# A fused encoder layer: output transposes moved later, keys stored feature-major, two score slots, weights stored two places ahead

## The edit

The output transposes (O) come two segments later, or more; in the head and in the sample tile the probability transposes (T) and values (V) come one later. The waits for q, keys and values ahead of the segments move to the first step that uses them, and the down projection waits for the hidden chunks that it reads. The scores of the first tile of every stream use two slots (halves of one tensor, the columns from 0 on), in place of two tensors in tile 0 alone; the head's projections then have all four banks. There are three buffers of probabilities in place of two. Keys are stored from the key bank that is there, features on the partitions, and the second key projection is gone; the host transposes. VectorE does its attention step before the `ch` segment's own work. The first five weight loads are issued behind the third block of the input, and a unit is stored to the scratch tensor two places earlier in the queue's order.

```diff
@@ attention_steps
     if t < 0:
-        for k in range(36):
-            p = min(last, (k * 27) // 32)
-            at[p] += [(name, k - d) for d, name in ((0, "S"), (2, "T"), (3, "V")) if 0 <= k - d < 32]
-            if k >= 4 and (k - 4) % 8 == 7:
-                at[p].append(("O", (k - 4) // 8))
+        for k in range(37):
+            p = min(last, (k * 27) // 34)
+            if k >= 5 and (k - 5) % 8 == 7:
+                at[p].append(("O", (k - 5) // 8))
+            at[p] += [(name, k - d) for d, name in ((4, "V"), (3, "T"), (0, "S")) if 0 <= k - d < 32]
         return at
     if t + 1 < SAMPLE:
         for k in range(32):
-            p = (k * 23) // 8
+            p = (k * 11) // 4
             for d, name in ((4, "V"), (3, "T"), (0, "S")):
                 at[p + d].append((name, k))
             if k % 8 == 7:
-                at[p + 5].append(("O", k // 8))
+                at[p + 7].append(("O", k // 8))
...
         for k in range(16):
             p = 4 + 4 * k
-            for d, name in ((3, "V"), (2, "T"), (1, "N"), (0, "S")):
-                at[p + d if p + d < len(segs) else last].append((name, k))
+            for d, name in ((4, "V"), (3, "T"), (1, "N"), (0, "S")):
+                at[p + d].append((name, k))
@@ score_pieces
-    cuts = sorted({0, 512 - 128 * s, 512, 640} if g.ti else {512 - 128 * s, 512, 640})
+    if not g.ti:
+        return [(0, 128 * (s + 1), g.half * 512)]
+    cuts = sorted({0, 512 - 128 * s, 512, 640})
@@ buffers
-        pr = [sbt(f"pr{i}", [128, 640], BF16) for i in range(2)]
+        pr = [sbt(f"pr{i}", [128, 640], BF16) for i in range(3)]
...
-        psS = [pst("psS", 1024)[0], psf[2]]
+        psS, _ = pst("psS", 1024)
+        psN = [TT(psS.h, [128, 1024], 512 * i) for i in range(2)]
...
-        def slot(t, k):
-
-            return psS[k % 2 if t == 0 else 0]
+        def slot(g, k):
+
+            return psN[k % 2] if g.prompt and g.ti == 0 else psS
@@ tensor_program
-            c = {"pe": 0, "bank": 0, "banks": 2}
+            c = {"pe": 0, "bank": 0}
...
-                c["bank"] = (b + 1) % c["banks"]
+                c["bank"] = (b + 1) % 4
...
                     if what == "S":
+                        if k == 0:
+                            e.wait_ge(s_q, 8 * g.t + 8)
+                            e.wait_ge(s_kT, 4 * g.t + 4)
...
                     elif what == "V":
+                        if k == 0:
+                            e.wait_ge(s_va, 4 * g.t + g.subs)
...
-                    if nx.storing:
-                        for sub in range(nx.subs):
-                            b = turn((s_st, n_st[t + 1, "k", sub]), "kst", t + 1, sub)
-                            close(tokens(wu, sub, xT0, 0, 8, b), "kst", t + 1, sub)
                     free(t, "k")
...
                     free(t, "v")
-                    e.wait_ge(s_q, 8 * (t + 1) + 8)
-                    e.wait_ge(s_kT, 4 * (t + 1) + 4)
-                    e.wait_ge(s_va, 4 * (t + 1) + nx.subs)
...
                         wu = weights(t, f"w2_{hf}_{kg}")
+                        if hf == 0 and sub == 0:
+                            e.wait_ge(s_hh, 22 * t + k0 + nk)
                         if kg == 0:
-                            if hf == 0 and sub == 0:
-                                e.wait_ge(s_hh, 22 * t + 22)
                             turn((s_x2, 8 * t + g.subs * hf + sub + 1), "w2", t, hf, sub)
...
-                if t < 0:
-                    held[2] = held[3] = (s_ex, 32)
-                    c["banks"] = 4
@@ scalar_program
                     if nx.storing:
-                        for sub in range(nx.subs):
-                            store_copy(t + 1, "k", sub, bank("kst", t + 1, sub))
+                        for m in range(4):
+                            store_copy(t + 1, "k", m, bank("k", t + 1, m), nx.n)
@@ vector_program
                         src = bank("k", t + 1, m)
+                        if nx.storing:
+                            e.wait_ge(s_st, n_st[t + 1, "k", m])
...
                     elif seg[0] == "ch":
+                        steps(t, pos)
                         cb = seg[1]
...
-                    steps(t, pos)
+                    if seg[0] != "ch":
+                        steps(t, pos)
@@ gpsimd_program
-            cast_load(e, 0)
             e.memset(sa[0].ap(0, [[1, 128]]), 0.0).then_inc(s_pset)
...
+            e.wait_ge(d_x[2], 16)
+            for n in range(NS):
+                cast_load(e, n)
             for sub in range(4):
                 root(0, 0, sub)
-                cast_load(e, sub + 1)
@@ sync_program
-                if USE[n] == cast_uses(kind) - 1:
-                    store_unit(n)
+                for m in (0, 1, 2) if n == 0 else (n + 2,):
+                    if m < len(UNITS) and USE[m] == cast_uses(UNITS[m][1]) - 1:
+                        store_unit(m)
...
                 if kind == "k" and nx.storing:
-                    store_kv(t + 1, "k")
+                    store_keys(t + 1)
                 elif kind == "v" and nx.storing:
-                    store_kv(t + 1, "v")
+                    store_values(t + 1)
```

More of the change, by code:

```diff
@@ L153, in attention_steps, with band @@
     return at
+def band(g, k):
+    return (640 if g.ti else 128 * (k // 8 + 1)) if g.prompt else 576
 def score_pieces(g, s):
-    cuts = sorted({0, 512 - 128 * s, 512, 640} if g.ti else {512 - 128 * s, 512, 640})
+    if not g.ti:
+        return [(0, 128 * (s + 1), g.half * 512)]
+    cuts = sorted({0, 512 - 128 * s, 512, 640})
     out = []
@@ L186, in build_program @@
     convo = dout("convo", [128, 64])
-    kp = dout("kp", [PB, KVR, AD])
+    kp = dout("kp", [PB, AD, KVR])
+    kn = dout("kn", [AD, SB * SL])
     vp = dout("vp", [PB, KVR, AD])
@@ L315, in build_program @@
             if g.storing:
-                for which in ("k", "v"):
-                    for sub in range(g.subs):
-                        n_st[g.t, which, sub] = k = k + 1
+                for m in range(4):
+                    n_st[g.t, "k", m] = k = k + 1
+                for sub in range(g.subs):
+                    n_st[g.t, "v", sub] = k = k + 1
         w_here, casts, loads = {}, [0] * NS, [0] * NS
@@ L328, in build_program @@
         for (t, which, sub), k in n_st.items():
-            per_buf[(k - 1) % 4] += 1 if t < SAMPLE else 2
+            per_buf[(k - 1) % 4] += 1 if t < SAMPLE or which == "k" else 2
             st_dma[k] = per_buf[(k - 1) % 4]
-        def slot(t, k):
-            return psS[k % 2 if t == 0 else 0]
+        def slot(g, k):
+            return psN[k % 2] if g.prompt and g.ti == 0 else psS
         def tensor_program(e):
-            c = {"pe": 0, "bank": 0, "banks": 2}
+            c = {"pe": 0, "bank": 0}
             held = {}
@@ L392, in scores @@
             def scores(g, k):
-                ps = slot(g.t, k)
-                open_bank(("S", k % 2 if g.t == 0 else 0), (s_ex, UB[g.t] + k + 1))
+                ps = slot(g, k)
+                for i in [k % 2] if g.prompt and g.ti == 0 else range(2):
+                    open_bank(("S", i), (s_ex, UB[g.t] + k + 1))
                 if g.prompt:
@@ L415, in turn_probabilities @@
                     e.wait_ge(s_p, k + 1)
-                p = pr[k % 2]
+                p = pr[k % 3]
                 if g.prompt:
-                    for j in range(0 if g.ti else 4 - k // 8, 5):
+                    for j in range(band(g, k) // 128):
                         ins = e.transpose(out=psT.ap(j * 128, [[1, 128]]), in_=p.ap(j * 128, [[1, 128]]),
@@ L434, in values @@
                     e.wait_ge(s_pt, UB[g.t] + k + 1)
-                    js = list(range(0 if g.ti else 4 - s, 5))
-                    for j in js:
-                        b = s - 4 + j
+                    nj = band(g, k) // 128
+                    for j in range(nj):
+                        b = s + 1 - nj + j
                         vb = g.half * 4 + b if b >= 0 else (1 - g.half) * 4 + 4 + b
@@ L440, in values @@
                                        rhs=va.ap(vb * 512 + h * 64, [[1, 64]]),
-                                       start=(j == js[0]), stop=(j == 4), skip_group_check=True)
+                                       start=(j == 0), stop=(j == nj - 1), skip_group_check=True)
                 else:
@@ L635, in bank, with store_copy @@
                 return psf[BANK[name]]
-            def store_copy(t, which, sub, src):
-                k = n_st[t, which, sub]
+            def store_copy(t, which, part, src, n):
+                k = n_st[t, which, part]
                 if k > 4:
                     e.wait_ge(d_st[(k - 1) % 4], 16 * st_dma[k - 4])
-                e.activation(out=st[(k - 1) % 4].ap(0, [[1, 512]]), in_=src.ap(0, [[1, 512]]),
+                e.activation(out=st[(k - 1) % 4].ap(0, [[1, n]]), in_=src.ap(0, [[1, n]]),
                              func=AF.Copy).then_inc(s_st)
@@ L648, in steps @@
                         e.wait_ge(s_mx, UB[g.t] + k + 1 if g.prompt else UB[g.t] + 2 * k + 2)
```

(46 more changed lines are left out.)

## The program it belongs to

```python
def band_attend(q, k, v, q_pos, k_pos, rel_bias):
    s = jnp.einsum('bqhd,bkhd->bhqk', q, k) * (HEAD_DIM ** -0.5)
    rel = q_pos[:, None] - k_pos[None, :]
    bias = rel_bias[:, jnp.clip(rel, -MAX_REL, MAX_REL) + MAX_REL]
    qc = q_pos // CHUNK          # CHUNK = 64
    kc = k_pos // CHUNK
    allowed = (k_pos >= 0) & (kc <= qc) & (kc >= qc - 8)
    p = jax.nn.softmax(jnp.where(allowed, s + bias, NEG_INF), axis=-1)
    return jnp.einsum('bhqk,bkhd->bqhd', p, v)

def mixer(xn, ...):              # D_MODEL 1024, 8 heads of 64, conv width 512
    cb, cc, ch, q, k, v, ga, gb = jnp.split(xn @ w_in, splits, axis=-1)
    cv, conv_state = causal_conv(cc * ch, conv_prefix, w_conv)
    ya = (cb * cv) @ w_conv_out
    o, new_k, new_v = attn_fn(heads(q), heads(k), heads(v))
    yb = o @ w_attn_out
    return (sigmoid(ga) * ya + sigmoid(gb) * yb) @ w_out, conv_state, new_k, new_v

x = x + mixer(rmsnorm(x, g_mix))
x = x + (silu(h @ w1) * (h @ w3)) @ w2      # h = rmsnorm(x, g_ffn), width 2816
y = rmsnorm(x, g_final)
```

## Where the time went without the edit

| | |
|---|---|
| median of 3 runs | 4226.99 us (4226.64 to 4228.08) |
| profiled execution | 4230.45 us |
| its span on the slowest core | 4228.9 us (4217.7 to 4228.9 over the cores) |
| PE busy | 3996.2 us (94%) |
| DVE busy | 1887.0 us (45%) |
| ACT busy | 1626.6 us (38%) |
| POOL busy | 385.8 us (9%) |
| chain that ended last | PE 87%, DVE 4%, issue 3%, ACT 2%, DMA 2% |
| mean granted TensorE clock | 0.987 to 0.989 of full speed |

### Profiler output for the unedited kernel

One profiled execution on the slowest core, in us unless ns is written; L12 is line 12 of the kernel. 1 busy time (PEld: TensorE's weight loads), 2 busy tenths in 40 slices (PEclk: granted clock), 3 DMA queues, 4 the chain that ended last, 5 costly groups with the idle time before them and its releaser, 6 DMA issues.

```text
span 4228.9 us, 71906 instructions; the slowest of 8 cores (4217.7 to 4228.9 us)
## 1 busy us (share of the span) xinstructions
PE 3996.2 (94%) x23928; PEld 2008.2 (47%) x23928; DVE 1887.0 (45%) x3404; ACT 1626.6 (38%) x3087; POOL 385.8 (9%) x610
## 2 busy tenths in 40 slices
PE   5899899999999999999999999999999999999888
PEld 2444344444445444444444444454444444445445
DVE  2444444444444444444354444444444454444443
ACT  3344234342333434343243434334243434434221
POOL 1111101001010101001010100101010010101000
PEclk9899999999999999999999999999999999999999
DMA  8698767564453536445463634535353443535647
GB/s 172 131 172 192 187 162 219 160 195 161 145 194 130 195 133 202 141 142 192 144 199 125 205 134 156 179 127 197 141 200 136 161 164 132 188 135 185 166 131 236
DMA packets 122429, 704.64 MB, mean 167 GB/s; under 512 B 13536, under 2 KB 18656, under 8 KB 62048
## 3 DMA queue, kind: packets, MB, share of 16 engines
q1 hardware_dynamic: 108528, 625.33, 43.6%
q0 software_dynamic: 13296, 67.38, 10.1%
q10 hardware_dynamic: 256, 7.34, 0.6%
HBM read 691.31 MB, written 83.39 MB: 183 GB/s over the span
## 4 chain that ended last, share of the span: by engine, by line
PE 87%; DVE 4%; issue 3%; ACT 2%; DMA 2%; POOL 0%; SPq 0%; DVEq 0%; ACTq 0%; POOLq 0%
PE psd L373 55%; PE psd L380 23%; PE psT L419 3%; PE psS L399 3%; PE psO L439 2%; DMA wsc<-wring 1%; PE psd L388 1%; ACT pr L658 1%; DMA xbuf<-xp 1%; DVE psS L779 1%; DVE arena L923 0%; ACT junk L620 0%; PE psT L462 0%; DVE on L845 0%; DMA wring<-wsc 0%
## 5 line engine op out<-in xcount | busy, mean ns | idle before, releaser
L373 PE MATMUL psd<-xT,wring 128*128 128x512 bf16 (+1 forms) x10880 | 2435.9, 376 | 30.6 <-DVE va L904 23.5
L373 PEld LDWEIGHTS psd<-xT,wring 128*128 128x128 bf16 x10880 | 1022.0, 98 | 1100.5 <-issue 73.8
L380 PE MATMUL psd<-wring,arena 128*128 128x512 bf16 x2904 | 670.3, 379 | 11.1 <-DVE arena L923 11.1
L658 ACT ACTIVATE pr<-psS,nmx 128x640 bf16<-128x640 f32 (+5 forms) x512 | 375.9, 734 | 559.9 <-DVE nmx L779 373.7
L919 DVE SCALAR_TENSOR_TENSOR sa<-sa,psd 128x512 f32<-128x512 f32 (+1 forms) x374 | 251.1, 671 | 645.7 <-ACT sa L727 644.6
L666 ACT ACTIVATE pT<-psT 128x640 bf16<-128x640 bf16 (+4 forms) x512 | 325.6, 636 | 522.9 <-PE psT L419 490.6
L779 DVE CUSTOM_DVE_ANT_1 psS<-psS,bias 128x640 f32<-128x640 f32 x336 | 278.2, 828 | 437.7 <-PE psS L399 437.5
L727 ACT ACTIVATE sa<-psd 128x512 f32<-128x512 f32 (+1 forms) x374 | 217.8, 582 | 540.9 <-PE psd L373 441.2
L380 PEld LDWEIGHTS psd<-wring,arena 128*128 128x128 bf16 x2904 | 267.6, 98 | 291.1 <-issue 13.6
L380 PE MATMUL psd<-wring,xT 128*128 128x512 bf16 x1728 | 387.5, 382 | 3.2 <-POOL xT L1020 1.6
L1010 POOL TENSOR_SCALAR vae<-var 128x1 f32<-128x1 f32 x198 | 60.3, 305 | 2920.0 <-ACT junk L620 2919.1
(11 more groups left out here) (89 smaller groups left out, 2601.5 us busy)
## 6 DMA issues: line engine op xcount, KB each, us to landing
wring<-wsc SPq DMA_DIRECT2D x390, 1024.0 KB, 5.0
wring<-wsc SPq DMA_DIRECT2D x91, 768.0 KB, 4.4
wring<-wt POOLq DMA_DIRECT2D x52, 1024.0 KB, 11.6
xbuf<-xp SPq DMA_DIRECT2D x64, 512.0 KB, 9.4
yp<-xbuf SPq DMA_DIRECT2D x64, 512.0 KB, 8.4
xst<-xp SPq DMA_DIRECT2D x60, 512.0 KB, 10.0
wsc<-wring SPq DMA_DIRECT2D x26, 1024.0 KB, 10.4
wring<-wt POOLq DMA_DIRECT2D x11, 768.0 KB, 9.2
```

What stands on the lines that cost most here:

```text
L373: ins = e.matmul(psf[b].ap(0, [[1, g.n]]), lhsT=wu(k0 + kc, c0, 128), rhs=rhs.ap(kc * 512, [[1, g.n]]), start=(kc == 0), stop=(kc == nk - 1))
L380: ins = e.matmul(psf[b].ap(0, [[1, 512]]), lhsT=lhs.ap((k0 + kc) * 512 + sub * 128, [[1, 128]]), rhs=wu(kc, 0, 512), start=(first and kc = ...
L658: e.activation(out=pr[k % 2].ap(c0, [[1, w]]), in_=slot(g.t, k).ap(c0, [[1, w]]), func=AF.Exp, scale=-1.0, bias=nmx.ap(k % 2, [[1, 1]]), a ...
```

## A guess before measuring

The prediction took TensorE to bound the kernel (busy 3996 of 4228.9 us). Matmuls removed 32, waits 81 and head 20, less 5 of new costs, gave 128 us off 4227: 4099 us, range 4074 to 4125.

## On the chip

The kernel now needs 4.3% less time.

The changed kernel takes 4045.8 us (4044.88 and 4046.76 us) against 4227 us before: ratio 0.957, 95% interval 0.9547 to 0.9593, faster.

The account below looks back on a forecast made before the run.

Parts of the forecast that it names:

- The second key projection is worth 32 us: TensorE's weights-moving matmuls: 144 that only form a token-major copy of the keys go, at 0.224 us each, 32 us.
- Four rows of waits give 81 of their 94 us: TensorE waits: normalised outputs 38 us, values ahead of the first segment 21, sample-tile scaling 13, last hidden chunks 9; together 81.
- a discount that nothing showed: TensorE's four waits counted below their length: 43.4 us as 38, 23.5 as 21, 16.0 as 13, 11.1 as 9.
- The output transposes wait less as they come two segments later, worth 38 us: TensorE's output transposes wait 43.4 us for normalised outputs; coming two or more segments later saves 38.
- The head gives 20 us, and the weight loads keep the rest: Head: four banks, later transposes and input loads not sharing with weights give 20 us; weight loads keep the rest.
- The 5 us of new costs: ScalarE reading the key bank before VectorE in storing tiles, and output transposes sharing a bank with probability transposes: 5 us allowed.

## Afterwards

### Why the prediction was wrong: the direction held, the time fell 28 us below the range

The prediction was 4099 us (4074 to 4125); the kernel takes 4045.8.

**Main cause of the outcome.** TensorE bounds the kernel (87% of the chain before, 94% after), and the change took away waits of TensorE: 221.8 us of them before, 92.7 after. Its busy time fell from 3996.2 to 3939.3 us. Each put back into the changed kernel, four parts cost: the attention schedule of the prompt tiles (pitch, place of the output transposes, VectorE's order) 55.7 us (4101.5 in place of 4045.8), the waits ahead of the segments and of the down projection 44.1, the late stores of weight units 21.4, the weight loads among the input blocks 10.0. The traces add 31.1 us for the second key projection and 16.0 for the waits of the sample tile's transposes; these two were not put back. That sums to 178 of the 181 us, but so near a match is in part luck: two of the parts cost more put back (55.7 and 44.1 us) than their waits took before (43.4 and 34.6), and the head's banks and slots are in none.

**"The second key projection is worth 32 us": right.** 144 matmuls left, and their group's busy time fell from 387.5 to 356.4 us.

**"Four rows of waits give 81 of their 94 us": 12 too low, for a discount that nothing showed.** The rows (normalised outputs, values ahead of the segments, the sample tile's scaled probabilities, the last hidden chunks) stood at 43.4, 23.5, 16.0 and 11.1 us and stand at 0.9 and nothing, 93 us less. I had cut each row in case the wait came back elsewhere. It didn't: with the waits for queries, keys, values and hidden chunks put back the kernel took 44.1 us more, even above the two rows' 35 us; in the new schedule the row of the hidden chunks is 18.4 us and not 11.1.

**"The output transposes wait less as they come two segments later, worth 38 us": right in size but for the discount, and not shown in cause.** With the transposes back at five segments behind the scores and all else changed the kernel took 4047.7 us, 1.9 more. With the pitch of the heads back as well, from 11/4 to 23/8 segments, it took 4097.4 us, and TensorE's wait for normalised outputs was 52.8 us. The old pitch put the last values of the third group of heads beside a convolution segment, where VectorE had two passes of 0.8 us and a product to do first; the new one puts them beside a down-projection segment with one 0.69 us addition. So the new pitch is enough to remove the wait, and the prediction did not have it. Whether the later place would be enough at the old pitch was not run: the waits there were up to 2.67 us, and two banks of 1.89 us are longer, so it may be. I read the later place off the diff and never laid the steps beside VectorE's work.

**"The head gives 20 us, and the weight loads keep the rest": 9 too low.** TensorE's first query result is copied at 29.7 in place of 40.1 us. The head's body takes 128.1 in place of 146.7 us, and 11 of those 18.6 us are busy time (117.6 to 106.7) at a granted clock of 0.96 in place of 0.88. I had counted its waits and not the lower clock around them. Nor did the loads keep the rest: over the head's body the DMA engines were busy 0.67 of the time before and 0.89 after, so they had room; the prediction had them busy 0.96 and 0.82 of the time, but 0.96 is the share of the first 60 us of the kernel before, and between 100 and 150 us it was 0.51. Of the start-up's 10.4 us, 9.9 came back when the first weight loads were put back among the input blocks. How the 18.6 us divide between the later steps, the four banks and the two slots was not run; with the old pitch and place of the transposes, VectorE's old order made the head's body 7 us longer.

**The step that was missing: where a unit's store stands in the DMA queue.** The sum put it at nothing, though the change names it, and with the stores back at their old place the kernel took 4067.3 us, 21.4 more. In the kernel before, a late store of a weight unit held GpSimd for 22.4 us. Behind it in GpSimd's program stood the merges of the output projection, and through VectorE it held TensorE for 12.5 us in tile 0; in tile 1 TensorE waited 6.3 us at the same place. The row "TensorE waits for VectorE's `sa`, 18.8 us in two waits" stood in the same view as the four rows that were counted; two waits of that length before 136 like instructions are no steady cost, and following one back through three engines would have led to the store.

The forecast was a gain of 128 us and the gain was 181. The store (21), the discount (12) and the head (9) are 42 of the 53 us missed; the other 11 are not traced to a step.

**Small terms.** The first tile of a stream has its scores in one piece, 96 matmuls fewer in all: TensorE is busy for 227.2 in place of 228.9 us in each such later body, in part for a granted clock of 1.00 in place of 0.99. The 5 us of new costs that I allowed are about right: the wait for a score slot grew from 1.0 to 8.3 us, 5.5 of them one wait in the head, as VectorE could not take up the first scores before the bias table had landed and been prepared.

### What to carry to other kernels

Where one engine bounds the kernel, a row of its short waits can be worth its whole length once the wait is moved behind other work of that engine, as here, where two rows that sum to 41.4 us cost 44.1 us put back; discount it only for a reason that a row shows. Before interleaved steps are moved, lay each step beside what the partner engine has to do in that segment: with the transposes at five segments the pitch, which decides that, was worth 50 us here; with the new pitch, two segments more of distance were worth 2. When two parts of a change can each remove the same wait, putting one back shows only that the other is enough. A single long wait deserves to be followed back to its first cause: here a weight load that waited for a store held the merges behind it in GpSimd's program.

### What the runs showed of the hardware

A wait can cost twice, as the clock may fall behind it. In the head of the changed kernel TensorE waited 5.45 us for a score slot that was held up by the bias table. The next bank of eight matmuls took 3.57 us, where the bank before the wait took 1.89:

```profile
50.27 1.89 PE L383 MATMUL psd<-xT,wring 128*128 128x512 bf16 x8
...
52.58 0.33 DVE L768 MEMSET bias<- 128x320 f32 x1 [3.18 <-DMA bias<-rbt]
...
57.61 0.27 PE L410 MATMUL psS<-kT,qz 128*128 128x128 bf16 x1 [5.45 <-ACT pr L663]
57.84 3.57 PE L383 MATMUL psd<-xT,wring 128*128 128x512 bf16 x8
```

The granted clock was 0.50 over the 3.57 us, the lower of the two levels, 1.2 GHz, and 1.00 over the 1.89 us, the upper, 2.4 GHz. The Trainium skill, "TensorE: Matmul & The Clock Gate", section "Wait — 56ns, not 53.3ns?", gives 426.7 ns from start to start of matmuls of 512 columns while the array is cold and 215.7 ns once warm. By that page eight take 3.4 and 1.7 us, an estimate from its figures. The trace agrees to 0.2 us with its 3.57 and 1.89. Of the 56.9 us of busy time that went, 31.1 are removed matmuls; 11 of the other 25.8 lie in the head. How the 25.8 divide between the higher clock and the shorter list of score pieces is not measured.
